# Two transformer blocks on eight cores: the lo parts of 40 weight tiles computed by VectorE instead of GpSimd, and three reorderings

## The diff under test

VectorE computes `w_lo` for the 40 whole weight tiles from the fourth tile of the output projection to the third tile of the last down projection (`DVE_LO`); GpSimd skips them and goes on with the tiles behind. In the last head, the third y_lo part goes from GpSimd to VectorE, the fourth from VectorE to GpSimd, and the first output tile's fourth and fifth steps each stand one place earlier in TensorE's order. ScalarE makes the `w_hi` of the second of those 40 tiles ahead of its wait for the residual `x_t`. One convolution tile stands ahead of the first scores of the attention. At the end, the rows are multiplied with the gains before the inverse root is known, and VectorE and ScalarE scale one half each.

```diff
--- before.py
+++ after.py
@@ -91,6 +91,7 @@
 FOLDED = (1, 2, 3)
 FOLDS = [T_MLP + 2 * KT * g + 2 * q for g in FOLDED for q in range(KT // 2)]
 FOLD_TILES = [d for q in range(KT // 2) for d in (q + KT // 2, q)]
+DVE_LO = (T_OUT1 + 3, T_KV - KT + 3)
 UNITS_7 = 7
 UNIT_RING = 6
 N_SPLIT = T_KV + 2 * D_ATTN // P
@@ -543,7 +544,7 @@
             for n in range(N_SPLIT):
                 if n in (1, 2) or n - 1 in FOLDS:
                     continue
-                if n in FOLDS:
+                if n in FOLDS or DVE_LO[0] <= n < DVE_LO[1]:
                     continue
                 hi, lo, raw = w_hi[:, n % SPLIT, :], w_lo[:, n % SPLIT, :], w_raw[:, n % RAW, :]
 
@@ -556,7 +557,7 @@
                     pool.wait_ge(sq_added, KT - 1)
                 if n == T_OUT1 + SPLIT - 1:
 
-                    for nth in (2, 4, 5):
+                    for nth in (3, 4, 5):
                         d = OUT1_ORDER[nth]
                         pool.wait_ge(mix_hi_ready, nth + 1)
                         pool.wait_ge(mix_split, nth)
@@ -571,6 +572,9 @@
                 if n == T_OUT1 + SPLIT - 2:
 
                     pool.wait_ge(k_moved, HEADS * LEVELS)
+                if n == DVE_LO[1]:
+
+                    pool.wait_ge(weight_split, classical(n))
                 pool.tensor_tensor(lo, raw, hi.bitcast(F32), ALU.subtract).then_inc(weight_split, 1)
 
 
@@ -801,7 +805,7 @@
                                      start=True, stop=True)
                 last.then_inc(update_done, 1)
                 if last_head:
-                    begin_out(0, OUT1_ORDER[1:3])
+                    begin_out(0, OUT1_ORDER[1:4])
                 else:
                     project_i(h + 1, range(2, 5))
 
@@ -814,7 +818,7 @@
                     last = pe.matmul(o, states[:, c, :], qd_t[:, tokens], start=False, stop=True)
                 last.then_inc(o_done, 1)
                 if last_head:
-                    begin_out(0, OUT1_ORDER[3:4])
+                    begin_out(0, OUT1_ORDER[4:5])
                 else:
                     project_i(h + 1, range(5, KT))
                 pe.wait_ge(o_sq, h + 1)
@@ -822,7 +826,6 @@
                 pe.matmul(psum[:, 5, 0:HW - BANK], ones[:, :], o_t[:, BANK - SKIP:], start=True, stop=True)\
                   .then_inc(o_mean, 1)
                 if last_head:
-                    begin_out(0, OUT1_ORDER[4:5])
                     mix_pool(0)
                     begin_out(1, OUT1_ORDER[:5])
                     mix_pool(1)
@@ -1022,10 +1025,14 @@
                 last.then_inc(done, 1)
 
             for s in range(UNITS + 3):
+                if s == 0:
+
+                    own_step(own_tiles_at(0)[0])
                 if s < UNITS:
                     scores(s)
                 for i, m in enumerate(own_tiles_at(s)):
-                    own_step(m)
+                    if s or i:
+                        own_step(m)
                     if s == 3:
 
                         weigh_values(0, range(2 * i, 2 * i + 2))
@@ -1242,7 +1249,10 @@
 
 
             for d in range(KT):
-                weight_hi_part(T_OUT1 + d + SPLIT)
+                if d != 1:
+                    weight_hi_part(T_OUT1 + d + SPLIT)
+                if d == 0:
+                    weight_hi_part(T_OUT1 + 1 + SPLIT)
                 act.wait_ge(*added(T_OUT1 + d))
                 act.activation(up_hi[:, d, :], x_t[:, d, 0:WIN], ACT.Copy, scale=col("norm_mlp_g", d)).then_inc(hi_part["mlp"], 1)
                 squares("mlp", d, x_t[:, d, 0:WIN], sq[:, d % 2, :], 2)
@@ -1501,6 +1511,8 @@
                    .then_inc(half_squared, 1)
             act.wait_ge(mean_added, 1)
             act.activation(rinv_tok[:, :], sum_2[:, 0:1], ACT.Sqrt, scale=1.0 / D, bias=eps2[:, :]).then_inc(tok_root, 1)
+            act.wait_ge(tok_inverse, 1)
+            act.activation(y_out[:, BANK:], y_out[:, BANK:], ACT.Copy, scale=rinv_tok[:, 0:1]).then_inc(y_out_ready[1], 1)
             store(act, 1)
 
         @block.vector
@@ -1624,7 +1636,7 @@
             def mix_lo_part(nth):
                 d = OUT1_ORDER[nth]
                 dve.wait_ge(mix_hi_ready, nth + 1)
-                if nth in (3, 6):
+                if nth == 6:
 
                     dve.wait_ge(mix_split, nth)
                 dve.tensor_tensor(y_lo[:, d, :], mix[:, d, :], y_hi[:, d, :].bitcast(F32), ALU.subtract).then_inc(mix_split, 1)
@@ -1714,6 +1726,7 @@
                 if last:
                     mix_lo_part(1)
                     take_pool_input(1)
+                    mix_lo_part(2)
 
                 chunk_decay = 2 * SEQ - (2 * SEQ >> LEVELS)
                 dve.wait_ge(k_moved, (h + 1) * LEVELS)
@@ -1734,7 +1747,6 @@
                     dve.wait_ge(v_turned, h + 1)
                     take_i(h + 1)
                 else:
-                    mix_lo_part(3)
                     pool_means(0)
                     pool_means(1)
                 dve.wait_ge(o_inv, h + 1)
@@ -1762,7 +1774,6 @@
                 dve.tensor_tensor(halves(x_t[:, d, 0:WIN]), halves(x_t[:, d, 0:WIN]), pair(bank), ALU.add)\
                    .then_inc(pair_read[bank // 2], 1)
 
-            dve.wait_ge(x_back, 16 * KT)
             def up_parts(d):
 
                 dve.wait_ge(hi_part["mlp"], d + 1)
@@ -1771,9 +1782,24 @@
                 if d:
                     add_square("mlp", d, sq_sum[:, :], lambda e: sq[:, e % 2, :])
 
+            def weight_lo_part(n):
+
+                if DVE_LO[0] <= n < DVE_LO[1]:
+                    dve.wait_ge(act_weight_hi, classical(n) - ACT_SPLIT + 4)
+                    if n == DVE_LO[0]:
+
+                        dve.wait_ge(weight_split, classical(n))
+                    dve.tensor_tensor(w_lo[:, n % SPLIT, :], w_raw[:, n % RAW, :], w_hi[:, n % SPLIT, :].bitcast(F32), ALU.subtract)\
+                       .then_inc(weight_split, 1)
+
+            weight_lo_part(T_OUT1 + SPLIT)
+            weight_lo_part(T_OUT1 + SPLIT + 1)
+            dve.wait_ge(x_back, 16 * KT)
             step(dve.memset(x_t[:, :, WIN:], 0.0))
             for d in range(KT):
                 add_to_x(T_OUT1 + d, d)
+                if d > 1:
+                    weight_lo_part(T_OUT1 + d + SPLIT)
                 if d:
                     up_parts(d - 1)
             up_parts(KT - 1)
@@ -1902,6 +1928,9 @@
                         act_lo_part(i + 2 * q - 2)
                     sum_lo(fold, 3)
                     second_sum(fold, i + 2 * q)
+                    if not more:
+                        weight_lo_part(n + KT)
+                        weight_lo_part(n + KT + 1)
                     if more:
                         make_sum(fold + 2, 0)
                     if q:
@@ -1919,6 +1948,7 @@
                 lower_rows_second(n + KT - 2)
                 act_lo_part(i + KT - 2)
                 act_lo_part(i + KT - 1)
+                weight_lo_part(n + KT + 2)
 
             def act_lo_part(i):
                 g, d = divmod(i, KT)
@@ -1959,10 +1989,13 @@
                         dve.wait_ge(*added(n))
                         dve.scalar_tensor_tensor(act_f[:, i % 2, :], z, 0.0, z, ALU.max, ALU.mult).then_inc(act_sq_ready, 1)
                         i += 1
+                        weight_lo_part(n + SPLIT)
                     else:
                         if g == 0 and d < KT // 2:
                             make_operands(d)
                         add_to_x(n, d, last_down + d)
+                        if not (g + 1 in FOLDED and d >= KT - SPLIT):
+                            weight_lo_part(n + SPLIT)
                         if g == 0 and d < KT // 2:
                             operand_lo_parts(d)
                         if g + 1 in FOLDED and d >= KT - SPLIT:
@@ -2202,16 +2235,18 @@
                 gated(q)
                 ffn_lo_part(q)
 
-            dve.wait_ge(half_squared, 2)
-            dve.tensor_tensor(sum_2[:, 0:1], sum_2[:, 0:1], sum_2[:, 1:2], ALU.add).then_inc(mean_added, 1)
+            dve.wait_ge(gain_row_loaded, 16)
+            for half in range(2):
+                features = slice(half * BANK, (half + 1) * BANK)
+                dve.wait_ge(half_squared, half + 1)
+                if half == 1:
+                    dve.tensor_tensor(sum_2[:, 0:1], sum_2[:, 0:1], sum_2[:, 1:2], ALU.add).then_inc(mean_added, 1)
+                step(dve.tensor_tensor(y_out[:, features], psum[:, 5 + half, :], gain_row[:, features], ALU.mult))
             dve.wait_ge(tok_root, 1)
             dve.reciprocal(rinv_tok[:, :], rinv_tok[:, :]).then_inc(tok_inverse, 1)
             dve.wait_ge(tok_inverse, 1)
-            dve.wait_ge(gain_row_loaded, 16)
-            for half in range(2):
-                features = slice(half * BANK, (half + 1) * BANK)
-                dve.scalar_tensor_tensor(y_out[:, features], psum[:, 5 + half, :], rinv_tok[:, 0:1], gain_row[:, features],
-                                         ALU.mult, ALU.mult).then_inc(y_out_ready[half], 1)
+            dve.wait_ge(dve_step, steps)
```

(1 more changed line is left out.)

## The computation

```python
def first_block(x, ...):
    h = rms_norm(x, norm_mix_g);  u = h @ w_in               # 1024 x 3328
    u_pool, q_raw, f_raw, i_raw, g_raw = split(u)
    y_pool = pool_mixer(u_pool, ...)                         # means over 2, 4, 8, 16 tokens, 4 small products
    y_hgrn = hgrn2_mixer(q_raw, f_raw, i_raw, g_raw, ...)    # gated linear recurrence, 6 heads of 128
    x = x + concat([y_pool, y_hgrn]) @ w_out                 # the output projection
    h2 = rms_norm(x, norm_mlp_g)
    x = x + square(relu(h2 @ w_up)) @ w_down                 # feed-forward part, 1024 x 4096 x 1024
    return rms_norm(x, final_norm_g)

def second_block(x, ...):
    z = rmsnorm(x) @ w_in_2 + b_in_2                         # q, k, v, two convolution inputs, two gates
    br_a = neighbourhood_attention(q, k, v, rpb_2) @ w_na_out_2
    br_b = silu(layernorm(dwconv31(c_a * sigmoid(c_b)))) @ w_conv_out_2
    x = x + (sigmoid(g_a) * br_a + sigmoid(g_b) * br_b) @ w_out_2
    up = dwconv3(rmsnorm(x) @ w_up_2);  gate, val = split(up)
    x = x + (gelu(gate) * val) @ w_down_2
    return rmsnorm(x, norm_f_g_2)                            # all in fp32, 1024 tokens x 1024 features
```

## The kernel as it stood

| | before |
|---|---|
| median of three runs | 1089.71 us (1089.29 to 1121.88) |
| profiled execution | 1089.11 us, span 1087.3 us on the slowest core |
| TensorE matmuls busy | 1072.8 us, 99% of the span |
| VectorE busy | 646.8 us, 59% |
| ScalarE busy | 469.4 us, 43% |
| GpSimd busy | 267.5 us, 25% |
| GpSimd's 80 instructions that make `w_lo` | 199.2 us in all, 2491 ns each |
| mean granted TensorE clock of the cores | 0.997 to 0.999 of full speed |

### One profiled run, no edit

The page is one execution under the profiler, slowest core; times in us unless marked ns, Lnnn a source line. Parts: engine busy times, 40 slices in busy tenths (PEclk is TensorE's granted clock), DMA queues, the critical chain, the costliest instruction groups (busy, mean ns, idle before and its releaser), DMA issues.

```text
span 1087.3 us, 18562 instructions; the slowest of 8 cores (1082.8 to 1087.3 us)
## 1 busy us (share of the span) xinstructions
PE 1072.8 (99%) x7437; PEld 1022.4 (94%) x7437; DVE 646.8 (59%) x1241; ACT 469.4 (43%) x767; POOL 267.5 (25%) x177
## 2 busy tenths in 40 slices
PE   9999999999999999999999999999999999999997
PEld 8898999989988999999999999999999898999997
DVE  5766474856684633989516921782464169448776
ACT  6543334334443432436513731573351543425554
POOL 1522232332333423310330042013341066000000
PEclk9999999999999999999999999999999989999999
DMA  8321111112105322213321331232181555499991
GB/s 273 104 59 40 39 39 43 56 40 58 39 20 154 94 78 78 78 53 104 102 79 54 99 115 60 78 97 82 36 290 59 174 195 158 150 313 321 327 332 63
DMA packets 36437, 126.01 MB, mean 116 GB/s; under 512 B 4592, under 2 KB 5104, under 8 KB 36352
## 3 DMA queue, kind: packets, MB, share of 16 engines
q1 hardware_dynamic: 35744, 124.24, 36.6%
q10 hardware_dynamic: 608, 0.59, 0.2%
HBM read 124.29 MB, written 0.52 MB: 115 GB/s over the span
## 4 chain that ended last, share of the span: by engine, by line
PE 90%; DMA 2%; ACT 2%; DVE 2%; SPq 1%; POOL 1%; issue 1%; ACTq 0%; DVEq 0%; POOLq 0%
PE psum L618 49%; PE psum L950 15%; PE psum L887 13%; PE psum L1072 2%; PE psum L740 2%; DMA w_raw<-in_weights 1%; PE psum L1009 1%; PE psum L981 1%; DMA x_t<-in_x_seq 1%; PE psum L800 1%; PE psum L625 1%; POOL w_lo L574 1%; PE psum L758 1%; PE psum L813 1%; PE psum L814 1%
## 5 line engine op out<-in xcount | busy, mean ns | idle before, releaser
L574 POOL TENSOR_TENSOR w_lo<-w_raw,w_hi 128x1024 fp32r<-128x1024 f32 x80 | 199.2, 2491 | 381.6 <-ACT w_hi L1241 367.3
L618 PE MATMUL psum<-act_hi,w_hi 128*128 128x304 f32 x512 | 113.9, 304 | 0.0
L618 PE MATMUL psum<-act_lo,w_hi 128*128 128x304 f32 x512 | 113.8, 303 | 0.0
L618 PE MATMUL psum<-act_hi,w_lo 128*128 128x304 f32 x512 | 112.6, 301 | 0.0
L1762 DVE TENSOR_TENSOR x_t<-x_t,psum 128x608 f32<-128x608 f32 x40 | 31.2, 784 | 129.3 <-PE psum L618 129.3
L618 PE MATMUL psum<-h_hi,w_hi 128*128 128x304 f32 (+2 forms) x384 | 104.1, 352 | 0.0
L618 PE MATMUL psum<-h_lo,w_hi 128*128 128x304 f32 (+2 forms) x384 | 100.6, 343 | 0.0
L618 PE MATMUL psum<-h_hi,w_lo 128*128 128x304 f32 (+2 forms) x384 | 100.2, 342 | 0.0
L1241 ACT ACTIVATE w_hi<-w_raw 128x1024 fp32r<-128x1024 f32 x53 | 55.7, 1051 | 79.6 <-PE psum L618 72.2
L618 PEld LDWEIGHTS psum<-act_lo,w_hi 128*128 128x128 f32 x512 | 84.5, 189 | 0.0
L618 PEld LDWEIGHTS psum<-act_hi,w_lo 128*128 128x128 f32 x512 | 84.1, 188 | 0.0
(11 more groups left out here) (304 smaller groups left out, 2428.9 us busy)
## 6 DMA issues: line engine op xcount, KB each, us to landing
w_own<-in_weights SPq DMA_DIRECT2D x110, 512.0 KB, 7.6
w_raw<-in_weights SPq DMA_DIRECT2D x106, 512.0 KB, 3.7
x_in<-in_x_seq SPq DMA_DIRECT2D x8, 512.0 KB, 11.6
x_t<-in_x_seq SPq DMA_DIRECT2D x8, 304.0 KB, 9.0
bias<-in_bias SPq DMA_DIRECT2D x8, 304.0 KB, 4.1
pool_inv<-in_pool_inv SPq DMA_DIRECT2D x1, 608.0 KB, 16.7
gain_row<-in_gain_row SPq DMA_DIRECT2D x1, 512.0 KB, 9.4
out<-y_out SPq DMA_DIRECT2D x1, 256.0 KB, 2.0
```

Source lines behind the costliest of these rows:

```text
L574: pool.tensor_tensor(lo, raw, hi.bitcast(F32), ALU.subtract).then_inc(weight_split, 1)
L618: last = pe.matmul(psum[:, bank + t, 0:width], w, a[:, k, first + t * width:first + (t + 1) * width], start=(k == order[0] and j == 0), st ...
```

## Expected

The prediction took TensorE, busy for 99% of the span, to bound the kernel where the change acts. It summed 1089.7 - 4.1 us of savings + 6.3 us of standstill = 1091.9 us, range 1087.5 to 1094.5.

## On the chip

The edit cost 0.53% of the run time.

| | before | after |
|---|---|---|
| median | 1089.71 us (1089.29 to 1089.75, 3 runs) | 1095.67 us (1094.05 to 1096.27, 4 runs) |
| ratio to the kernel before | | 1.0053, 95% interval 1.0041 to 1.0066 |
| span of the slowest core, profiled execution | 1087.3 us | 1093.5 us |
| median span of the two dies | 1084.5 and 1084.1 us | 1089.1 and 1089.7 us |
| VectorE busy | 646.8 us | 668.0 us |

The kernel became slower by 0.5%, some 6 us. The forecast had 1091.9 us, and 1094.5 us at the upper end.

The account below looks back on a forecast made before the run.

Parts of the forecast that it names:

- 6.3 and 4.1 us: Cost of TensorE standing still at three folded groups' ends, 6.3 us, and total saving from TensorE's shortened waits, 4.1 us.
- TensorE bounds the kernel and 49 us more of VectorE's work makes no lag elsewhere: Where the change acts, TensorE is 99% busy; VectorE, 59% busy, takes 49 us more without lag between whole tiles.
- the seventh product would stand still for 2.1 us in three groups: Folded groups' ends: the seventh product waits for the first upper-row sum, some 2.1 us each, 6.3 us in all.
- the standstill is the whole price: Folded groups' ends: the sum adds 6.3 us for TensorE standing still and no other cost.
- the reorderings give back 4.1 us: Output projection, first scores and end: TensorE's waits filled or removed and one scaling taken away, together 4.1 us saved.
- the last head's step: Wait of 1.1 us for the states: filled with one step of the output projection, about 0.85 us saved.
- the earlier hi and lo parts: Output projection: both parts come ahead of the residual's arrival, removing the wait for a GpSimd lo part, 1.7 us saved.
- First scores: Wait of 1.2 us before the first scores: filled with a convolution tile, about 1.1 us saved.
- End: Kernel's end: one of two scalings in a row taken away, partly paid by the early products, about 0.4 us saved.

## Looking back

### Why the direction was right and the size was not

**The main cause.** VectorE makes the lo part of the second whole weight tile behind each folded group ahead of the group's last sums. TensorE's seventh and last product of the group waits for the first upper-row sum, because it overwrites the bank that this sum reads. That holds TensorE for 2.0 us of waiting in each of three groups, and on seven of eight cores its clock then fell to half, once or twice. Putting that lo part behind the upper rows and the first sum of the lower rows, with everything else of the change kept, gave 1086.58 us, where the changed kernel has 1095.67 us and the kernel before, run beside it, 1089.74 us. So this one position costs 9.1 us, and the rest of the change gains 3.2 us (2.0 to 5.2 by the interval of the ratio). The forecast had 6.3 and 4.1 us: of its miss of 3.8 us, 2.8 us lie in the cost and 0.9 us in the savings.

**That TensorE bounds the kernel and 49 us more of VectorE's work makes no lag elsewhere: right but for 0.3 us.** One more lo part stands ahead of something that TensorE waits for. At the start of the first down projection VectorE makes it ahead of the last lo part of the activation, and the first down product waits 0.3 us for that. All eight cores of the changed kernel show this, none of the kernel before (timeline of the changed kernel's slowest core):

```profile
432.14 1.23 DVE L1792 TENSOR_TENSOR w_lo<-w_raw,w_hi 128x1024 fp32r<-128x1024 f32 x1 [1.73 <-ACT w_hi L1248]
433.28 0.78 DVE L1958 TENSOR_TENSOR act_lo<-act_f,act_hi 128x608 fp32r<-128x608 f32 x1
...
434.12 0.30 PEld L622 LDWEIGHTS psum<-act_hi,w_hi 128*128 128x128 f32 x2 [0.29 <-DVE act_lo L1958]
```

VectorE's busy time rose by only 21 us, though its 40 lo parts take 48.9 us. Beside a running GpSimd some of its instructions had been drawn out. The split of the folded operands shows it (duration ns min/median/max of eight), first before, then after:

```profile
L1807 DVE TENSOR_TENSOR t_lo<-act_f,t_hi x8: 775/782/2987, 444.9 to 475.2; 128x608 fp32r<-128x608 f32 x8
```

```profile
L1833 DVE TENSOR_TENSOR t_lo<-act_f,t_hi x8: 781/783/785, 440.6 to 465.8; 128x608 fp32r<-128x608 f32 x8
```

The longest fell from 2987 to 785 ns with GpSimd at rest; before, it ran from 453.92 us beside a lo part that GpSimd had begun at 453.78 us. This agrees with the Trainium skill, page GPSIMD Engine Reference, section Specifications, which says that GpSimd's SBUF interfaces are shared with VectorE and contend with its instructions that have two SBUF inputs.

**That the seventh product would stand still for 2.1 us in three groups: right.** The trace shows a gap of 2.2 us in the weight loads and 2.0 us of wait. A core on which the clock didn't fall took 254.3 us for the folded part, 6.6 us more than before; the forecast said 6.3 us.

**That the standstill is the whole price: this is the step that failed.** The cost was put at 6.3 us and measured 9.1 us. The forecast let TensorE go on at full speed after each standstill. On the chip the granted clock was 0.50 for some 3.4 us behind it, in 8 of the 24 group ends of the eight cores, and matmuls took 0.46 us instead of 0.30. Each fall cost the core 1.4 to 1.7 us. On core 7 the first lay within the folded part, which took 256.0 us instead of the 254.3 us without a fall, and the second in the work from the last folded product to the first of the next stage, which took 55.3 us instead of 53.9 us. The metric is the slowest core, and in the profiled execution that was core 7, with two falls: 6.6 + 1.7 + 1.4 = 9.7 us, near the 9.1 us. When the activation's lo part was put ahead, so that each wait shrank from 2.0 to 1.3 us, no group end showed a fall and the kernel took 1090.92 us, 4.8 us less for 2.1 us less waiting. A clock of 0.50 is the lower of the two levels that the Trainium skill names, page TensorE: Matmul & The Clock Gate, section What's actually happening: 1.2 GHz beside 2.4 GHz. The trace agrees.

**That the reorderings give back 4.1 us: nearly right, 3.2 us.** By stages it is 2.2 and 1.2 us, less the 0.3 us at the first down product and 0.2 us at the end, 2.9 us.
- Output projection: 2.5 us expected from the last head's step and from the earlier hi and lo parts; the stage became 2.2 us shorter in the mean of the cores (66.6 to 64.4 us). The wait of 1.7 us had been read on one core; on the others it was between 0.2 and 1.7 us.
- First scores: 1.1 us expected, 1.2 us measured on cores without a fall of the clock.
- End: 0.4 us expected, none seen. The stretch from the start of the last down product to the end of the span is 5.8 to 6.0 us before and 5.9 to 6.3 us after, 0.2 us longer in the mean. On the slowest cores of the two profiles, the last store was issued earlier behind the last matmul (2.8 us after its start instead of 3.3 us), but it took longer to land: the two stores now go out 0.24 us apart instead of 0.67 us, and the second took 2.5 us to land instead of 2.1 us. Why the rest of the gain went was not tried.

```profile
1087.50 0.40 PE L1079 MATMUL psum<-down_lo,ffn_hi 128*128 128x512 f32 x1
...
1090.03 0.35 SPq L450 DMA_DIRECT2D out<-y_out  x1
1090.27 0.36 ACTq L450 DMA_DIRECT2D out<-y_out  x1
```

These are the last matmul and the two stores in the changed kernel's timeline.

**What stays open.** Which group end a core's clock falls at differs from core to core, and no run here settles what picks it. With the three lo parts alone moved and no reordering, the wait for a GpSimd lo part in the output projection was 2.2 to 2.5 us on four cores, and there too the clock fell on two of them. The clock also falls at times in the attention part, before and after the change (the slowest core of both profiles is one where it did); that moves the slowest core by up to about 2.6 us and is not the change's doing.

### What to carry to other kernels

When work moves to an engine that is half idle, ask at each place what stands behind it in that engine's list, and whether the bottleneck engine waits for that: here 36 of 40 moved instructions cost nothing that shows, one cost 0.3 us, and three cost 9 us until they were moved a few lines down. A standstill of TensorE is priced with what its clock may do afterwards, on the worst of the cores, not with its length alone. A wait that is to be saved should be read on all cores, for one core's list can show the largest of them.

### What the runs showed that was not expected

- The same three standstills of 2.0 us of wait were followed by a fall of the clock in 8 of 24 group ends, in two different kernels; with waits of 1.3 us it was 0 of 24. About 0.7 us less waiting per group was worth 1.6 us per group in the time of the slowest core.
- Taking GpSimd's lo parts away shortened VectorE's own instructions so much that 48.9 us of new work raised its busy time by only 21 us.
